# Whole-layer passes over three groups of tokens, with the expert work of finished tiles placed inside the next group's steps

## The chip, the core and the metric

One NeuronCore of a Trainium2 chip runs the whole program in one launch. The engines are TensorE (PE, matrix products), VectorE (DVE), ScalarE (ACT), GpSimd (POOL) and SyncE (SP); SP and ACT issue plain transfers, POOL issues the indirect ones (gathers), and all of these go through the core's 16 DMA engines. On-chip memory is SBUF, with PSUM as the place where PE writes its products. The metric is device time in microseconds (us), the median of several executions. Everything is float32.

## The reference

One layer of a streaming encoder, for 512 tokens of one prompt and 16 new tokens of each of 8 running streams: 640 tokens of width 1024, five tiles of 128.

```
xn = rmsnorm(x)
q, k, v, c, gates = split(xn @ w_in)           # widths 1024, 1024, 1024, 2048, 2048
A  = differential attention(rms(q), rms(k), v) # 8 heads, two softmax maps each
     -> rmsnorm per head -> w_attn_out
C  = GLU(c) -> causal depthwise conv, 31 taps -> LayerNorm -> swish -> w_conv_out
h  = x + (sigmoid(g_a) * A + sigmoid(g_c) * C) @ w_out
y  = h + PEER(rmsnorm(h))
```

PEER, for each token and each of 8 heads: a query product with `w_pq`, scores against 2 x 128 sub-keys, the 16 best of 128 on each side, the 16 best of the 256 pair sums, a softmax over these 16 (`g`), and then

```
u   = expert_u[idx];  act = gelu(dot(u, xt))
out = sum over heads and ranks of  g * act * expert_v[idx]
```

`idx` selects among 16,384 experts. A row of `expert_u` and of `expert_v` is 4 KB each, and 640 tokens x 8 heads x 16 ranks = 81,920 row pairs are fetched. Keys, values and the last 30 convolution inputs are outputs too.

## The kernel before

The program is four stages, each a block of its own with a queue per engine, and each ends before the next starts. They work on all 640 tokens.

- `project` (lines 160 to 482): norm, and the products with `w_in` for GLU (L317, L319), q, k and v (L281). Convolution taps run on POOL (L235, L237) and DVE (L448).
- `attend` (lines 483 to 850): the rest of the taps on DVE (L832), attention of the streams (L611 to L629) and of the prompt (L642 to L660).
- `merge` (lines 857 to 1108): gates, output products (L931, L932, L985), the second norm.
- `retrieve` (lines 1109 to 1434): the scores of PEER, and the experts.

In `retrieve` a gather (L1167) fetches 128 rows of 8 KB, one expert (its u and v halves) for each token of a tile, into one of `UV_RING` = 7 buffers. There are 5 tiles x 8 heads x 16 ranks = 640 gathers. DVE takes the dot product of the u half with the tokens (L1415), and ACT takes gelu of two dots at a time (L1318). DVE multiplies by the softmax weight (L1428). ACT makes a diagonal 128x128 matrix of the result (L1327), and PE multiplies it with the v half in two 128x512 products that accumulate in PSUM (L1248). Each gather raises `v_used` by one, and gather g waits for `v_used` = g - 6, so that a buffer goes back to the ring by itself. DVE's selection for the step after the next (`top`, L1351 to L1393) is cut into five parts that stand between the dots. PE's query products of the prompt (L1226) stand between the expert products of the first tile. Each engine's order is written out by hand. Gathers start only when the first selection is done, late in the program.

Of the kernel before, what the change touches and what calls it, by code (L numbers as in the profile page):

```python
# [18 lines left out]
PT = PROMPT // P  # L34
# [12 lines left out]
K_COL, V_COL, C_COL, G_COL = D, 2 * D, 3 * D, 5 * D  # L47
WCH = 256
# [3 lines left out]
UV_RING = 7  # L52
AHEAD = 2
U_LEN = HIST + PROMPT + STREAMS * (HIST + NEW)
US = HIST + PROMPT


C_GMIX, C_BGATE, C_BDW, C_GCLN, C_BCLN, C_GFFN, C_GSUB = 0, 8, 24, 32, 40, 48, 56
C_M, C_NM, C_SEL, C_DW = 57, 58, 59, 59 + 2 * HEADS - 1
COLS = C_DW + DT * TAPS  # L60

R_GQ, R_GK, R_LAM, R_IOTA, R_GFFN = 0, DH, 2 * DH, 6 * DH, 6 * DH + TOPK
ROWS = R_GFFN + D


class Chain:

# [11 lines left out]
    def restart(self):  # L79

        self.settled()
        self.eng.sem_clear(self.sem)
        self.n = 0

class Memory:


    def __init__(self, nc, ctx):
        def sb(name, shape, dt=F32):
            return ctx.enter_context(nc.sbuf_tensor(name, shape, dt))

        slab_a = sb("slab_a", [P, DT * TOK])
        slab_d = sb("slab_d", [P, DT * TOK])
        slab_e = sb("slab_e", [P, DT * TOK])
        slab_qk = sb("slab_qk", [P, 2 * DT * TOK])
        slab_u = sb("slab_u", [P, DT * U_LEN])
        self.slab_u = slab_u  # L100
        self.slab_w = slab_w = sb("slab_w", [P, 9216])
        self.work = sb("work", [P, 8192])
        self.cols = cols = sb("cols", [P, COLS])
        self.rows = sb("rows", [P, ROWS])
        self.ident = sb("ident", [P, P])
        self.ones = sb("ones", [P, P])
        self.lam = sb("lam", [P, 16])
        self.small = sb("small", [P, 64])
        self.psum = ctx.enter_context(nc.psum_tensor("psum", [P, 8, 512], F32))

        self.v_stored = ctx.enter_context(nc.semaphore("v_stored"))
        self.cache_in = [ctx.enter_context(nc.semaphore(f"cache_in{s}")) for s in range(2)]
        self.pair_landed = [ctx.enter_context(nc.semaphore(f"pair_landed{s}")) for s in range(4)]

        channels = lambda s: s[:, :].rearrange("p (c t) -> p c t", c=DT)
        tiles = lambda s: s[:, :].rearrange("p (i n) -> p i n", i=TILES)
        self.xnT, self.h = channels(slab_a), tiles(slab_a)
        self.v, self.mT = tiles(slab_d), channels(slab_d)
        self.oT, self.xn2 = channels(slab_e), tiles(slab_e)
        self.qkT = slab_qk[:, :].rearrange("p (g t) -> p g t", g=2 * HEADS)  # L120
        self.scores = slab_qk[:, :].rearrange("p (n k) -> p n k", k=2 * NKEYS)
        self.scores_ig = slab_qk[:, :].rearrange("p (i g k) -> p i g k", i=TILES, g=2 * PH)
        self.uT = slab_u[:, :].rearrange("p (c t) -> p c t", c=DT)
        self.yT = self.uT[:, :, 0:TOK]

        self.acc_p = slab_e[:, 0:PROMPT]
        self.acc_s = self.work[:, 7168:8192].rearrange("p (c n q) -> p c n q", c=DT, n=STREAMS)

        self.wk = [slab_w[:, s * DT * WCH:(s + 1) * DT * WCH].rearrange("p (c n) -> p c n", c=DT) for s in range(2)]
        self.wu = [slab_w[:, s * D:(s + 1) * D].rearrange("p (c n) -> p c n", c=DT) for s in range(8)]  # L130
        self.wo = [slab_w[:, s * 4 * D:(s + 1) * 4 * D].rearrange("p (c n) -> p c n", c=DT) for s in range(2)]

        self.cache = [slab_w[:, b:b + 3072] for b in (6144, 3072)]

        self.w_pair = [self.work[:, 2688 + s * D:2688 + (s + 1) * D].rearrange("p (c n) -> p c n", c=DT) for s in range(4)]
        self.pair_keys = [self.work[:, 6784 + s * P:6912 + s * P] for s in range(4)]
        self.w_dw = cols[:, C_DW:C_DW + DT * TAPS].rearrange("p (c k) -> p c k", c=DT)

    def col(self, c, j=0):

        return self.cols[:, bass.ds(c + j, 1)]


def by_channels(w, c0, n):

    return w.rearrange("(c p) n -> p c n", p=P)[:, :, bass.ds(c0, n)]


def columns_of(t):

    return t[:, 0:PROMPT], t[:, PROMPT:TOK]


def tile_columns(place):

    i = (place - 1) % TILES
    return slice(i * P, (i + 1) * P)


def project(nc, ctx, m, xT, w_in, cols_d, rows_d, ident_d, ck_T, cv, cc_T, k_p, k_s, v_p, v_s, c_p, c_s):  # L160

    def sem(name):
        return ctx.enter_context(nc.semaphore(name))

    consts_in, hist_in = sem("consts_in"), sem("hist_in")
    xT_in = [sem(f"xT_in{k}") for k in range(DT // 2)]
    w_landed = [sem("w_landed0"), sem("w_landed1")]
    ones_set, hist_zero = sem("ones_set"), sem("hist_zero")
    sq_ready, sq_used = sem("sq_ready"), sem("sq_used")
# [169 lines left out]
    def _(act):  # L339
        for c in range(DT):  # L340
            act.wait_ge(xT_in[c // 2], 16)
            if c >= 2:
                act.wait_ge(sq_used, c - 1)
# [1151 lines left out]
```

## Time and profile before

| what | value |
|---|---|
| median of 3 runs | 2887.75 us (2885.31 to 2889.22) |
| the profiled execution | 2882.89 us, span 2881.1 us |
| PE busy, share of the span | 2394.5 us, 83% |
| DVE busy | 1673.0 us, 58% |
| ACT busy | 636.0 us, 22% |
| POOL busy | 979.8 us, 34% |
| DMA bytes, mean rate | 758.32 MB, 263 GB/s |
| granted PE clock, mean | 0.924 of 2.4 GHz |

The span is the time from the first to the last instruction of the profiled execution. Busy shares are means over stages that are limited by different things, so each stage has to be read by itself. PE's records are modelled at their ends: a float32 product leaves two records that overlap, and its price is the distance from start to start, or the length of a run divided by its number. A granted clock of 1.00 is 2.4 GHz, 0.50 is 1.2 GHz, and a value between the two is a mean over a stretch that had both.

### The profile page before, as it was taken

The page shows a single profiled execution, that of the slowest core. Times are in us where ns is not written, and L with a number is a line of the kernel's source. Part 1 is how long each engine was busy: PE and PEld are TensorE (multiplying, and loading weights), DVE is VectorE, ACT ScalarE, POOL GpSimd, SP SyncE. Part 2 cuts the span into 40 slices and gives each one's busy share as a digit, 9 for nine tenths or more (in the row PEclk, how much of TensorE's full clock was granted, in tenths as well). Part 3 has the DMA queues.
Part 4 walks back from the last instruction along what each step waited for, and adds up shares of the span by engine and source line. Part 5 has one row for each costly group of instructions (what it writes and reads, how often), then busy time and mean ns, then how long its engine had stood idle before and what let it go on. Part 6 is the DMA issues. An engine that isn't in the chain of part 4 may idle for free.

```text
span 2881.1 us, 25046 instructions
## 1 busy us (share of the span) xinstructions
PE 2394.5 (83%) x7336; PEld 1262.5 (44%) x7336; DVE 1673.0 (58%) x3888; ACT 636.0 (22%) x1737; POOL 979.8 (34%) x842
## 2 busy tenths in 40 slices
PE   8987578899999999699998787777777777777776
PEld 4566367677555555444443232223332322322332
DVE  1058987775310001466666677767777677667764
ACT  1011010233210102232322222222222222222222
POOL 0069950200000000144443444444434444444442
PEclk9999789666799999899999999999999999999999
DMA  4241112100222230899998999999999999999998
GB/s 122 58 60 44 44 51 89 40 31 32 59 59 58 58 128 9 271 407 409 409 406 335 422 416 410 420 387 421 415 415 398 405 418 421 412 388 419 413 415 353
DMA packets 212654, 758.32 MB, mean 263 GB/s; under 512 B 21824, under 2 KB 123072, under 8 KB 130624
## 3 DMA queue, kind: packets, MB, share of 16 engines
q0 software_dynamic: 93504, 674.86, 57.7%
q1 hardware_dynamic: 116160, 79.55, 9.4%
q10 hardware_dynamic: 2880, 2.62, 0.3%
q8 instruction: 47, 0.77, 0.1%
q14 instruction: 63, 0.52, 0.0%
HBM read 748.00 MB, written 8.97 MB: 263 GB/s over the span
## 4 chain that ended last, share of the span: by engine, by line
DMA 28%; PE 21%; DVE 8%; issue 2%; ACT 2%; POOL 0%; SPq 0%; POOLq 0%; DVEq 0%; ACTq 0%
DMA slab_w<-in_exp_uv,work 17%; PE psum L1248 17%; DMA slab_u<-in_exp_uv,work 10%; DVE psum L1415 3%; PE psum L1226 3%; ACT work L1327 1%; DMA work<-in_sk_T 1%; PE psum L1198 1%; DVE work L1428 1%; DVE work L1391 1%; DVE work L1388 0%; PE psum L1235 0%; DVE work L1354 0%; DVE work L1355 0%; POOL slab_w L1167 0%
## 5 line engine op out<-in xcount | busy, mean ns | idle before, releaser
L1248 PE MATMUL psum<-slab_w,work 128*128 128x512 f32 x1468 | 719.1, 629 | 193.1 <-ACT work L1327 176.6
L1167 POOL DMA_INDIRECT slab_w<-in_exp_uv,work x367 | 405.8, 1106 | 1065.9 <-PE psum L1248 568.2
L1248 PE MATMUL psum<-slab_u,work 128*128 128x512 f32 x1092 | 530.9, 622 | 139.7 <-ACT work L1327 124.1
L1248 PEld LDWEIGHTS psum<-slab_w,work 128*128 128x128 f32 x1468 | 280.7, 199 | 609.5 <-issue 325.6
L1167 POOL DMA_INDIRECT slab_u<-in_exp_uv,work x273 | 310.7, 1138 | 395.8 <-PE psum L1248 385.3
L1248 PEld LDWEIGHTS psum<-slab_u,work 128*128 128x128 f32 x1092 | 205.7, 196 | 443.6 <-issue 234.0
L1415 DVE CUSTOM_DVE_ANT_0 psum<-slab_w,slab_u 128x1024 f32<-128x1024 f32 x184 | 227.0, 1233 | 202.5 <-DMA slab_w<-in_exp_uv,work 201.5
L1327 ACT ACTIVATE work<-ident,work 128x128 f32<-128x128 f32 x640 | 223.8, 394 | 341.7 <-DVE work L1428 329.6
L1415 DVE CUSTOM_DVE_ANT_0 rows<-slab_w,slab_u 128x1024 f32<-128x1024 f32 x183 | 224.0, 1224 | 97.0 <-DMA slab_w<-in_exp_uv,work 61.3
L1415 DVE CUSTOM_DVE_ANT_0 psum<-slab_u 128x1024 f32<-128x1024 f32 x136 | 167.7, 1233 | 152.0 <-DMA slab_u<-in_exp_uv,work 151.3
L1318 ACT ACTIVATE work<-work 128x2 f32<-128x2 f32 x320 | 65.1, 204 | 848.7 <-DVE work L1415 848.6
L281 PE MATMUL psum<-slab_w,slab_a 128*128 128x256 f32 x960 | 235.6, 407 | 2.0 <-DVE slab_u L431 1.9
L281 PEld LDWEIGHTS psum<-slab_w,slab_a 128*128 128x128 f32 x960 | 195.7, 207 | 32.2 <-DVE slab_u L431 2.1
L1415 DVE CUSTOM_DVE_ANT_0 rows<-slab_u 128x1024 f32<-128x1024 f32 x137 | 168.0, 1226 | 43.4 <-DMA slab_u<-in_exp_uv,work 40.9
L1081 DVE TENSOR_TENSOR work<-psum,work 128x512 f32<-128x512 f32 (+1 forms) x32 | 14.2, 486 | 242.8 <-ACT work L1028 242.8
L317 PE MATMUL psum<-slab_a,slab_w 128*128 128x512 f32 x256 | 132.6, 600 | 7.0 <-DVE slab_a L424 7.0
L448 DVE SCALAR_TENSOR_TENSOR work<-slab_u,cols,work 128x512 f32<-128x512 f32 x120 | 128.9, 1074 | 15.4 <-DVE work L448 14.4
L931 PE MATMUL psum<-slab_a,slab_w 128*128 128x512 f32 x256 | 131.1, 594 | 0.0
L1226 PE MATMUL psum<-slab_d,work 128*128 128x512 f32 x256 | 130.7, 592 | 0.0
L235 POOL TENSOR_TENSOR work<-slab_u,cols 128x1024 f32<-128x1024 f32 (+1 forms) x60 | 98.2, 1636 | 4.5
L1428 DVE SCALAR_TENSOR_TENSOR work<-work,small 128x2 f32<-128x2 f32 x320 | 70.5, 220 | 50.3 <-ACT work L1318 46.4
L291 PE MATMUL psum<-ident,work 128*128 128x128 f32 x80 | 19.6, 331 | 79.4 <-DVE work L469 79.4
(212 smaller groups left out, 2751.1 us busy)
## 6 DMA issues: line engine op xcount, KB each, us to landing
slab_w<-in_w_in SPq DMA_DIRECT2D x32, 512.0 KB, 4.0
work<-in_w_pq SPq DMA_DIRECT2D x32, 512.0 KB, 8.0
slab_w<-in_w_in SPq DMA_DIRECT2D x12, 1024.0 KB, 5.1
slab_w<-in_exp_uv,work POOLq DMA_INDIRECT x367, 10.0
slab_u<-in_exp_uv,work POOLq DMA_INDIRECT x273, 10.0
slab_w<-in_ck_T SPq DMA_DIRECT2D x8, 512.0 KB, 3.6
slab_w<-in_cv SPq DMA_DIRECT2D x8, 512.0 KB, 4.5
slab_w<-in_w_ao SPq DMA_DIRECT2D x8, 512.0 KB, 5.2
```

The source lines that it names most:

```text
L235: nc.gpsimd.tensor_tensor(product, u, w, ALU.mult).then_inc(s_tap, 1)
L281: last = nc.tensor.matmul(psum[:, i, 0:WCH], xnT[:, c, i * P:(i + 1) * P], wk[s][:, c, :], start=(c == 0), stop=(c == DT - 1))
L317: nc.tensor.matmul(psum[:, glu[s][part], :], w, xnT[:, k, 0:PROMPT], start=(k == 0), stop=(k == DT - 1))
L448: nc.vector.scalar_tensor_tensor(acc, u, w, acc, ALU.mult, ALU.add).then_inc(tap, 1)
L931: nc.tensor.matmul(psum[:, t[part], :], w, a, start=(k == 0), stop=(k == DT - 1))
L1167: nc.gpsimd.indirect_dma_start(out=uv[g % UV_RING], out_offset=None, in_=exp_uv, in_offset=bass.IndirectOffsetOnAxis(ap=idx[n % 4][:, k:k ...
L1226: made = nc.tensor.matmul(psum[:, 2 + s, :], w_pair[slot][:, k, :], m.mT[:, k, 0:PROMPT], start=(k == 0), stop=(k == DT - 1))
L1248: last = nc.tensor.matmul(psum[:, s, :], diag[k % 4], uv[g % UV_RING][:, D + s * 512:D + (s + 1) * 512], start=(h == 0 and k == 0), stop=( ...
L1318: nc.scalar.activation(a_act[s][:, pair], a_dot[s][:, pair], ACT.Gelu_apprx_tanh).then_inc(acted, 1)
L1327: nc.scalar.activation(diag[k % 4], m.ident[:, :], ACT.Copy, scale=wt[s][:, k:k + 1]).then_inc(diag_ready, 1)
L1415: nc.vector.tensor_tensor_reduce(junk[k % 2], uv[g % UV_RING][:, 0:D], xs, 1.0, 0.0, ALU.mult, ALU.add, a_dot[s][:, k:k + 1]).then_inc(dot ...
L1428: nc.vector.scalar_tensor_tensor(wt[s][:, pair], ex[s][:, pair], er[:, s:s + 1], a_act[s][:, pair], ALU.mult, ALU.mult).then_inc(w_ready, 1)
```

## The change

One block replaces the four stages. The tokens are taken in three groups: the 128 tokens of the streams, then the first and the second 256 of the prompt. Each group passes through the whole layer. Weights lie in 48 blocks of 1 MB, of which three fit (`W_RING`), and SP reads all 48 again for each group. One function, `walk`, sets the order of the work, and each engine runs its own part of that order.

The experts are taken in units of four gathers, called a quad here. A gather now holds four ranks for each of 32 tokens, not one rank for each of 128. A quad is four DVE dots (L1207), one gelu (L867), four ACT copies that scale a 128x32 matrix `gi` (mask times softmax weight, L873), and eight PE products of a 128x32 stationary matrix with 512 columns (L645), written to the four 32-partition parts of two PSUM banks. The 32 quads of a tile are 160 in all. `Weave` places them among the steps of the next group in proportion to written costs: quads 0 to 31 (first tile) from the first group's query passes on, 32 to 95 from the second group's, 96 to 159 from the third's, of which 46 stand after everything else. At a place `quad(i)`, DVE does the dots of quad i, while ACT and PE do the gelu, copies and products of quad i - 1. `v_used` goes up once per quad, and gather n waits for `v_used` = (n - 7) // 4 + 1.

All convolution taps are on DVE (L998, L1001), the square roots and reciprocals of the norms are taken on replicated rows (L678, L919), and small PE products (L632) move the indices and weights into the 32-token layout. The two normed rows of a tile go to DRAM and come back at tile starts (L830, L832, L879).

```diff
+T_OF = (STREAMS * NEW, 256, 256)
+GLU, QK, V, MERGE, OUT, PQ, BLOCKS = 0, 8, 16, 20, 36, 40, 48
+W_RING = 3
 UV_RING = 7
+QUADS = TILES * PH * 4
...
+class Weave:
+    def open(self, last, total):
+        self.first, self.last, self.total, self.spent = self.i, last, total, 0.0
+
+    def pay(self, cost):
+        self.spent += cost
+        due = self.first + int((self.last - self.first) * self.spent / self.total)
+        while self.i < min(due, self.last):
+            self.quad(self.i)
+            self.i += 1
...
+COST_QUERY = (11.0, 22.0, 22.0)
+COST_ATTEND = (3.0, 6.0, 8.0)
...
+        for s in range(18 + (g > 0)):
+            attend(g, s)
+            some_taps()
+            pay(COST_ATTEND[g])
...
+        for it in range(PH + 2):
+            if it < PH:
+                query(g, it)
+            if 1 <= it <= PH:
+                for t in range(NT[g]):
+                    top(g, t, it - 1)
+            if it >= 2:
+                for t in range(NT[g]):
+                    spread(g, t, it - 2)
...
+            if it >= 2:
+                weave.pay(COST_QUERY[g])
+            elif g > 0:
+                weave.pay(COST_QUERY[g])
+    weave.close()
+    quad(QUADS)
...
+        for n in range(W_RING, GROUPS * BLOCKS):
+            g, b = divmod(n, BLOCKS)
+            sp.wait_ge(blk_ps, n - W_RING + 1)
...
+                if i >= UV_RING:
+                    pool.wait_ge(v_used, (i - UV_RING) // 4 + 1)
...
+        def quad(i):
+            i -= 1
...
+            pe.wait_ge(diag_ready, i + 1)
...
+            for s in range(2):
+                for j in range(4):
+                    last = nc.tensor.matmul(psum[32 * j:32 * j + 32, s, :], wst[i % 2][:, j, :], uv[(4 * i + j) % UV_RING][:, D + s * 512:D + (s + 1) * 512],
+                                            start=(i % 32 == 0), stop=(i % 32 == 31))
+            last.then_inc(v_used, 1)
...
+                act.wait_ge(dots, 4 * k + 4)
+                nc.scalar.activation(a_act[k % 2], a_dot[k % 2], ACT.Gelu_apprx_tanh).then_inc(acted, 1)
...
+                for j in range(4):
+                    last = nc.scalar.activation(wst[k % 2][:, j, :], gi[head % 2][:, 4 * j + k % 4, :], ACT.Copy, scale=a_act[k % 2][:, j:j + 1])
+                last.then_inc(diag_ready, 1)
...
+            for j in range(4):
+                n = 4 * i + j
+                dve.wait_ge(uv_landed[n % UV_RING], 16 * (n // UV_RING + 1))
+                row = uv[n % UV_RING][:, 0:D]
+                nc.vector.tensor_tensor_reduce(row, row, xs[:, j, :], 1.0, 0.0, ALU.mult, ALU.add, a_dot[i % 2][:, j:j + 1]).then_inc(dots, 1)
...
-                if g >= UV_RING:
-                    pool.wait_ge(v_used, g - UV_RING + 1)
...
-                for s in range(2):
-                    last = nc.tensor.matmul(psum[:, s, :], diag[k % 4], uv[g % UV_RING][:, D + s * 512:D + (s + 1) * 512],
-                                            start=(h == 0 and k == 0), stop=(h == PH - 1 and k == TOPK - 1))
-                last.then_inc(v_used, 1)
...
-                elif q <= 5 and n + AHEAD < STEPS:
-                    top(n + AHEAD, q - 1)
```

How the orders stand, at the two places that matter below. First ACT between two selections, before: L1318 is gelu of two dots, L1327 makes a diagonal, L1269 is the softmax exponential.

```order
L1318 ACTIVATE work<-work 128x2 [waits dots]
L1327 ACTIVATE work<-ident,work 128x128 [waits v_used,w_ready]
L1327 ACTIVATE work<-ident,work 128x128 [waits v_used]
L1269 ACT_TABLE_LOAD
L1269 ACTIVATE work,small<-work,small 128x16 [waits best_ready]
L1318 ACT_TABLE_LOAD
L1318 ACTIVATE work<-work 128x2 [waits dots]
```

And ACT in a query pass of the second group after the change: L857 is the softmax exponential (two tiles), L867 and L873 are a quad's gelu and copies.

```order
L853 ACTIVATE work<-psum 128x512 [waits best_ready,aux_ps]
L857 ACT_TABLE_LOAD [waits sc_ready]
L857 ACTIVATE work,small<-work,small 128x16 [waits best_ready] x2
L867 ACT_TABLE_LOAD
L867 ACTIVATE small<-small 128x4 [waits dots]
L873 ACTIVATE wst<-gi,small 128x32 [waits v_used,gi_ready,acted]
L873 ACTIVATE wst<-gi,small 128x32 x3
L867 ACTIVATE small<-small 128x4 [waits dots]
L873 ACTIVATE wst<-gi,small 128x32 [waits v_used,gi_ready,acted]
L873 ACTIVATE wst<-gi,small 128x32 x3
```

Before, pairs of dots were handled throughout a selection; now the gelus of a pass stand together behind the exponentials of both tiles, which wait for both selections (`best_ready`).

PE before, in the first tile of `retrieve`: L1248 are expert products, L1226 query products.

```order
L1248 MATMUL psum<-slab_u,work 128x512 [waits uv_landed4,diag_ready]
L1248 MATMUL psum<-slab_u,work 128x512
L1226 MATMUL psum<-slab_d,work 128x512
L1248 MATMUL psum<-slab_u,work 128x512 [waits uv_landed5,diag_ready]
L1248 MATMUL psum<-slab_u,work 128x512
L1226 MATMUL psum<-slab_d,work 128x512
```

PE after, in the GLU of the second group: L399 are one weight block's products, L645 a quad's.

```order
L399 MATMUL psum<-xn,w 128x256 [waits blk_act,w_landed1]
L399 MATMUL psum<-xn,w 128x256 x15
L645 MATMUL psum<-uv,wst 32x512 [waits diag_ready]
L645 MATMUL psum<-uv,wst 32x512 x7
L399 MATMUL psum<-xn,w 128x256 [waits blk_act,w_landed2]
L399 MATMUL psum<-xn,w 128x256 x15
L399 MATMUL psum<-xn,w 128x256 [waits blk_dve,w_landed0]
L399 MATMUL psum<-xn,w 128x256 x15
L645 MATMUL psum<-uv,wst 32x512 [waits diag_ready]
L645 MATMUL psum<-uv,wst 32x512 x7
```

The expert products moved from a stage of their own to between the weight blocks of another group, four gathers at a time.

## Rows read from the trace of the kernel before

**Rows 1.** windows by stage: us, busy per engine (instructions), PEclk, DMA share, GB/s.

```profile
24.00:165.00 141.00, 140.29 (x512) 78.08 (x512) 11.60 (x21) 6.03 (x16) 0.00 (x0) 0.99 0.20 54
...
502.00:733.00 231.00, 214.94 (x1168) 173.76 (x1168) 148.42 (x368) 70.20 (x262) 30.07 (x49) 0.65 0.10 35
733.00:1058.00 325.00, 322.58 (x1152) 176.62 (x1152) 49.94 (x78) 42.33 (x64) 0.00 (x0) 0.97 0.21 58
...
1208.00:1560.00 352.00, 347.47 (x888) 159.04 (x888) 230.65 (x608) 98.98 (x261) 155.32 (x128) 0.99 1.00 396
1560.00:2881.00 1321.00, 993.84 (x2056) 391.73 (x2056) 913.22 (x2362) 335.81 (x927) 554.26 (x506) 0.95 0.98 405
```

**Rows 2.** page part 3, DMA queues: packets, MB, share of 16 engines.

```profile
q0 software_dynamic: 93504, 674.86, 57.7%
q1 hardware_dynamic: 116160, 79.55, 9.4%
```

**Rows 3.** chain of waits, 2293 to 2310 us, last tiles: start, us, what.

```profile
2293.30 3.71 PE psum L1248 x8
2297.02 0.26 issue
2297.28 1.99 POOL slab_u L1167
...
2299.57 10.07 DMA slab_u<-in_exp_uv,work
...
2309.66 1.23 DVE psum L1415
```

**Rows 4.** timeline, first tile: start, us, engine line op, [idle before <-releaser].

```profile
1208.04 0.69 ACT L1327 ACTIVATE work<-ident,work 128x128 f32<-128x128 f32 x2 [0.75 <-DVE work L1428]
...
1212.34 1.74 POOL L1167 DMA_INDIRECT slab_w<-in_exp_uv,work  x1 [41.05 <-PE psum L1248]
...
1218.73 1.23 DVE L1415 CUSTOM_DVE_ANT_0 psum<-slab_w,slab_u 128x1024 f32<-128x1024 f32 x1 [1.53 <-DMA slab_w<-in_exp_uv,work]
...
1219.88 0.14 DVE L1415 DVE_READ_ACCUMULATOR2_ANT work<- 128x1 f32 x1
...
1220.06 0.20 ACT L1318 ACTIVATE work<-work 128x2 f32<-128x2 f32 x1 [3.27 <-DVE work L1415]
```

**Rows 5.** chain of waits in two PE runs: start, us, what, instructions.

```profile
1160.54 1.79 PE psum L1198 x16
...
1212.07 0.86 PE psum L1226 x2
```

**Rows 6.** timeline of PE, stream attention: start, us, line, tile, shapes, instructions.

```profile
570.60 0.45 PE L611 MATMUL psum<-slab_w,work 128*32 128x128 f32 x8
570.84 0.25 PE L612 MATMUL psum<-work 128*32 128x16 f32 x8
...
584.68 0.68 PE L611 MATMUL psum<-slab_w,work 128*32 128x128 f32 x8
585.11 0.33 PE L612 MATMUL psum<-work 128*32 128x16 f32 x8
```

**Rows 7.** windows of PE at that place: us, busy, PEclk, DMA share, GB/s.

```profile
584.00:586.00 2.00, 2.00 (x24) 0.50 0.04 8
```

**Rows 8.** DVE by line and form: ns min/median/max or mean, count.

```profile
L421 DVE RECIPROCAL work<-work x1: 4154/4154/4154, 18.7 to 18.7; 128x640 f32<-128x640 f32 x1
...
L817 DVE SCALAR_TENSOR_TENSOR work<-work,small x32: 334/555/753, 513.0 to 719.6; 128x128 f32<-128x128 f32 x8, 128x256 f32<-128x256 f32 x8, 128x384 f32<-128x384 f32 x8, 128x512 f32<-128x512 f32 x8
...
L799 DVE TENSOR_REDUCE small<-psum 128x2 f32<-128x1024 f32 x8 | 9.7, 1215 | 0.1
```

**Rows 9.** timeline of DVE, start of one selection and of the next.

```profile
1153.84 0.49 DVE L1351 MAX8 work<-work 128x8 f32<-128x128 f32 x2 [15.20 <-ACT work L1298]
...
1162.16 0.48 DVE L1351 MAX8 work<-work 128x8 f32<-128x128 f32 x2
```

**Rows 10.** ACT by line and form: busy us, mean ns.

```profile
L1318 ACT ACT_TABLE_LOAD x40 | 51.3, 1283 | 0.7
```

More of the change, by code:

```diff
@@ L33 @@
 TILES = TOK // P
-PT = PROMPT // P
 CHUNK = 64
@@ L83, in restart @@
         self.n = 0
[L88 to L141, printed above, removed]
@@ L144, in by_channels, with __init__, close @@
[L144 to L160, printed above, removed]
+class Weave:
+    def __init__(self, quad):
+        self.quad, self.i = quad, 0
+    def open(self, last, total):
[6 more added lines that the diff above has]
+            self.i += 1
+    def close(self):
+        while self.i < self.last:
+            self.quad(self.i)
+            self.i += 1
@@ new lines, in attend, with lnsum @@
+        def attend(g, k):
+            if g == 0:
+                attend_streams(k)
+            else:
+                attend_prompt(g, k)
+        def lnsum(g):
+            a = AUX * g + 9
+            pe.wait_ge(tap, DT * TAPS * (g + 1))
+            if g == 0:
+                pe.wait_ge(s_done, 16)
+            aux_free(a)
+            for j in range(DT):
+                last = nc.tensor.matmul(aux(a)[:, 0:T_OF[g]], ones, y[g][:, j, :], start=(j == 0), stop=(j == DT - 1))
+            last.then_inc(aux_ps, 1)
@@ L338, in _, with conv @@
+        def conv(g, first, end):
+            pass
+        walk(norm, glu, qk, values, attend, conv, lnsum, onorm, lnsq, merge, out, rows, query, top, spread, quad)
     @block.scalar
     def _(act):
[L340 to L343, printed above, removed]
-            nc.scalar.activation(sq[c % 2], xnT[:, c, :], ACT.Square).then_inc(sq_ready, 1)
-        act.wait_ge(var_ready, 2)
-        nc.scalar.activation(std, rB, ACT.Sqrt).then_inc(std_ready, 1)
@@ L404, in _, with conv @@
+        def conv(g, first, end):
+            if end == DT * TAPS and g == 2:
+                act.wait_ge(tail_kept, 2)
+                act.dma_start(c_p, tail[:, :]).then_inc(c_stored, 16)
+        walk(norm, glu, qk, values, attend, conv, lnsum, onorm, lnsq, merge, out, rows, query, top, spread, quad)
     @block.vector
@@ L1447, in lay_out, with program @@
+        walk(norm, glu, qk, values, attend, conv, lnsum, onorm, lnsq, merge, out, rows, query, top, spread, quad)
+def program(nc, *args):
+    with ExitStack() as ctx:
+        encoder(nc, ctx, *args)
 def lay_out(inp):
```

2060 lines of the change are left out of this document (947 added, 1113 removed).

## The prediction

> **What bounds the kernel now.** I read the windows by stage first, then the DMA queues, then the chain of waits late in the run. The windows show two programs one behind the other [rows 1]. Until 1208 us PE is the busy engine (140 of 141 us in the GLU, 323 of 325 in the merge) and DMA is nearly idle (share 0.10 to 0.21). From 1208 on DMA is full: share 1.00, then 0.98, at 396 and 405 GB/s. The gathers move 674.86 MB of the traffic [rows 2]. That is 1.054 MB each; at 405 GB/s a gather costs 2.60 us and four cost 10.4. The 640 gathers take 2881 - 1208 = 1673 us, 2.61 each. Nothing that is cheaper on an engine helps there; only an earlier start of the gathers does, and 1208 us of nearly idle DMA is what the change could win.
>
> The late chain shows how the ring is held together [rows 3]: products end, 0.26 us later POOL issues, the gather lands 10.07 us after the issue, a dot of 1.23 follows. That trip is long, but seven buffers return to the ring one by one, so several trips overlap and DMA stays full.
>
> **The change, part by part.** *The ring.* The fourth gather of quad i, number 4i+3, waits for `v_used` = i, so for all products of quad i-1. It needs landing and dot before quad i can have its gelu, copies and products, and these free the fourth gather of quad i+1. So consecutive quads form one loop with nothing that overlaps, however many buffers there are. Its length from rows:
> - products done to issue 0.26 [rows 3];
> - issue to the dot's start with an empty queue: 1218.73 - 1212.34 = 6.39 [rows 4]; with a full one 10.07 [rows 3];
> - one dot 1.23 and its accumulator read 0.14; gelu 0.20 [rows 4];
> - four copies of 128x32: two of 128x128 take 0.69 [rows 4], so four cost at most 1.4; I take 1.1, since a column count of a quarter can't cost more;
> - eight products of 512 columns. One alone costs 0.86 from start to start and one of 128 costs 1.79/8 = 0.22 [rows 5]. Before, four 32-wide products of 128 columns (8 records) gave way to the next line after 570.84 - 570.60 = 0.24, where one behind the other they would need 0.89; so the four run side by side [rows 6]. Two rounds of 0.86 with a start each: 2.0 us. In the same code at 1.2 GHz [rows 7] it was 585.11 - 584.68 = 0.43 [rows 6], so 3.8 us there.
>
> The sum is 0.26 + 6.39 + 1.37 + 0.20 + 1.1 + 2.0 = 11.3, with gaps 11.4 us; 13.2 at half clock. The DMA needs only 10.4 for the four gathers, so a run of quads is bound by the loop, not by DMA.
>
> The Trainium skill, TensorE: Matmul & The Clock Gate, section "Measured speedup vs the span model", gives 2.38 times for three column tiles. By it eight products would cost about 8 x 0.86 / 3, an estimate of 2.3 us; the trace's 0.24 against 0.89 says nearly four.
>
> *The base, without quads.* GLU: 140.29 us for 640 tokens and 16 column blocks of 8 contractions is 1.71 ns for a column [rows 1], so one weight block (16 products) costs 7.0 us for 256 tokens and 3.5 for 128. The 1 MB of weights for it lands in 2.6 us of DMA time. Each of the 48 blocks is read two times more than before: 96 x 1.05 = 101 MB, 249 us of DMA. DMA then has 675 + 80 + 101 MB, 2110 us of work, less than the time that comes out below, so I cost it at nothing. DVE: a reciprocal costs 4.154/640 = 6.5 ns an element and a tap is 0.33 for 128 columns and, between 0.33 and 0.75, about 0.48 for 256 [rows 8]. A selection costs 1162.16 - 1153.84 = 8.32 us [rows 9].
> - A 256-group: GLU 8 x 7.0 = 56; q and k 8 x 8.5 = 68 (DVE: reciprocal of 512 columns 3.3, two scalings 1.0, eight taps 3.8, gaps); v 4 x 7.5 = 30; attention 19 steps, where DVE has eight taps and about 2.3 us of softmax work, 6.1 each = 116, and with twice the keys (reduction 1.22 [rows 8]) 7.2 each = 137; merge 16 x 7.0 = 112; output 28; norms 40; row norm 14; the first query passes with the first selections 50. That makes 514 and 535.
> - The first group until its gathers start: half the blocks, and 18 stream steps of about 6.5: start 20, GLU 28, q and k 40, v 14, attention 117, norms 25, merge and output 70, rows 7, query 15 to 20, together 340.
> - Selections left: 7 x 8.32 = 58 in the first group, 14 x 8.32 = 116 in the second and in the third.
>
> Base: 340 + 58 + 514 + 116 + 535 + 116 = 1679 us.
>
> *The quads in the steps.* 114 stand before the tail, counted in the order of `walk`.
> - 39 stand in 18 query passes, two or three to a pass. ACT's gelu of the last quad stands behind both exponentials, so behind DVE's two selections. Only then does its loop close, and two loops run in series after the selections: 22.8 less what the next pass's start covers, about 21. 18 x 21 + 3 thirds x 11.4 = 412 us. Table loads of 1.28 us [rows 10] lie twice in each pass, beside DVE's work.
> - 4 alone in the first group's passes: dots 4 x 1.23, 4.9, and 2 of waiting: 28.
> - 21 in attention: dots 4.9; ACT's place is reached before DVE's, but table load, gelu, copies, products and 6.4 of gather outlast the taps by about 5: 21 x 9.9 = 208.
> - 10 in q and k: 10 x 8 = 80 by the same count, since DVE has less to do.
> - 40 in steps that PE bounds: 2.0 of products each, the dots beside PE, 1.5 for late ones: 140.
>
> Sum 868. *The tail*: 46 quads alone, 11.4 at full clock and 13.2 at half; PE is busy for 2 to 4 us of each loop, so I take 12.5: 575. The trace shows 1.2 GHz inside the stream attention (mean 0.65 over that stage [rows 1]), where short products alternate with waits.
>
> The Trainium skill, the same page, section "HAM oscillation — how this bites in real kernels", describes a loop of short matmul bursts between DMA waits that runs at the half rate in every burst; by it the tail is 46 x 13.2 = 607, an estimate. That speaks against the change; the 0.65 agrees as far as it goes.
>
> Five reloads of the token rows and the end: 27. Total 1679 + 868 + 575 + 27 = 3149 us of span. The profiled execution is 1.8 us over its span and the median 4.9 over that: 3155. That is 9% more than before: gathers start 870 us earlier, and the loop and the dots on a full DVE take more than that back.
>
> **Rivals.**
> *The loop is covered* (faster). If the products of quad i-1 end 10 us or more before DVE comes to quad i, only engine time counts: dots on DVE in 74 quads 363, products 40 x 2 = 80, tail at DMA speed 46 x 10.4 = 478: 1679 + 443 + 478 + 27 + 7 = 2634. For it: the quads in fronts have on average 1339/114 = 11.7 us of base work each, about one loop. Against it: the gelu of i-1 stands at the place of quad i on ACT, so the spread doesn't start the loop early. It decides once half of the 520 us of waits is hidden (below 2888).
> *Longer loops.* Weights and other gathers share the 16 DMA engines, and landing full is 10.07 against 6.39; with PE at half clock a loop has 5.4 more. On the 106 quads of passes, attention and tail, half of that is 286: 3440; all of it 572: 3727. For it: SP reads blocks all through the fronts. Against it: a queue that empties once a loop.
> *Products one behind the other.* Then a quad has 6.9 of PE and not 2.0: 4.9 on 146 quads, 715: 3870. Rows 6 speak against it; those products have 128 columns, not 512.
> *DMA still decides.* 340 and 2110 less the small part moved by then: about 2400. It needs a full queue in all steps, which the loop forbids.
>
> **Chances and range.** Forecast as it stands (2930 to 3330) 0.50; covered, in full or by more than half, 0.24; longer loops 0.19; products in series 0.04; DMA 0.01; within 0.2% (about what a measurement can tell) 0.02. Faster: covered and DMA, 0.25. Slower 0.73. The range takes in most of the covered cases and the half of the longer loops: 2700 to 3500. Its own range for the forecast is 2930 to 3330, from 11.4 to 13.2 us in the tail and a wait of 3 to 7 us in attention.
>
> **What would show it.** Right: in the profile after, the last 575 us have some 12.5 us for each four gathers, DMA at about 340 GB/s, POOL waiting there for PE L645, DVE L1207 waiting for a gather once per quad, and a granted clock well below 0.9. In query passes two such waits follow each two selections. The eight products of a quad take some 2 us at full clock. Gathers start near 340 us. Wrong: DMA above 390 GB/s in passes and tail (then the loop is covered), products of 7 us (in series), or a DVE that hardly waits in the fronts, where the time would have to lie in the base.

## The result

The changed kernel takes 3347.33 us (median of 4 runs, 3343.84 to 3349.71) against 2886.71 us for the kernel before on the same chips: ratio 1.1594, 95% interval 1.1573 to 1.1614. It is 16% slower. The forecast was slower, 3155 us, range 2700 to 3500.

The windows of the kernel after, cut at the forecast's borders (us; busy time of PE, PEld, DVE, ACT, POOL with instructions; PEclk; DMA share; GB/s). The stretches are: up to the first gather; the first group's query passes; the second group up to its passes; its passes; the third group up to its passes; its passes; the tail.

```profile
0.00:360.00 360.00, 274.58 (x1997) 252.71 (x1998) 180.02 (x555) 62.00 (x164) 2.63 (x7) 0.80 0.49 181
360.00:485.00 125.00, 44.21 (x418) 29.24 (x418) 73.68 (x274) 23.68 (x58) 18.89 (x19) 0.63 0.64 229
485.00:1119.00 634.00, 435.62 (x1982) 312.93 (x1978) 364.60 (x722) 153.78 (x359) 110.62 (x104) 0.81 0.65 250
1119.00:1484.00 365.00, 132.37 (x1075) 66.42 (x1076) 216.00 (x713) 58.99 (x158) 76.10 (x73) 0.63 0.62 237
1484.00:2339.00 855.00, 525.09 (x2386) 336.19 (x2388) 474.83 (x883) 214.18 (x476) 196.62 (x180) 0.77 0.73 285
2339.00:2740.00 401.00, 136.57 (x1103) 64.48 (x1092) 226.35 (x726) 54.98 (x160) 90.37 (x84) 0.61 0.62 235
2740.00:3346.00 606.00, 165.60 (x740) 27.34 (x736) 234.29 (x379) 53.48 (x230) 193.99 (x181) 0.57 0.84 321
```

Where the kernel before had DMA at 0.98 to 1.00 for its last 1673 us [rows 1], DMA is now at 0.62 to 0.73 through 2380 us of woven steps and at 0.84 in the tail. In none of these windows is it full. PE's granted clock, 0.95 to 0.99 in the expert stage before, is 0.57 in the tail. The queues (packets, MB, share of 16 engines):

```profile
q0 software_dynamic: 92160, 671.13, 51.8%
q1 hardware_dynamic: 27040, 170.32, 13.4%
q10 hardware_dynamic: 7024, 27.85, 2.6%
```

The gathers move what they did [rows 2]; the plain transfers grew by 116 MB (q1 by 91, and q10 by 25, from 2.62 before), of which 101 MB are weights read again.

The loop of one quad in the tail (timeline: start, us, engine, line, what it waited for):

```profile
3009.16 1.52 POOL L375 DMA_INDIRECT uv<-in_exp_uv,idx  x1 [7.50 <-PE psum L645]
...
3015.27 1.23 DVE L1207 CUSTOM_DVE_ANT_0 uv<-uv,xs 128x1024 f32<-128x1024 f32 x1 [2.56 <-DMA uv<-in_exp_uv,idx]
...
3016.54 0.20 ACT L867 ACTIVATE small<-small 128x4 f32<-128x4 f32 x1 [11.38 <-DVE small L1207]
3016.78 0.96 ACT L873 ACTIVATE wst<-gi,small 128x32 f32<-128x32 f32 x4
...
3017.79 3.64 PE L645 MATMUL psum<-uv,wst 128*32 128x512 f32 x16 [8.93 <-ACT wst L873]
...
3021.74 1.53 POOL L375 DMA_INDIRECT uv<-in_exp_uv,idx  x1 [6.99 <-PE psum L645]
```

Read it from the top: POOL issues the late gather at 3009.16 after 7.5 us of waiting for products (the gather issued here is the fourth of the next quad), its dot starts 6.11 us later, gelu 1.27 later, the copies, then the products at 3017.79 for 3.64 us; at 3021.74 POOL issues the next. That is 12.6 us for four gathers. Over the tail the median from one quad's products to the next is 12.46 us. And the waits (engine and line, for whom, us in total, times, longest):

```profile
POOL uv L375 <- PE psum L645: 2068.6, 158, 57.5
...
PE psum L645 <- ACT wst L873: 1014.6, 129, 28.4
DVE uv L1207 <- DMA uv<-in_exp_uv,idx: 1003.3, 398, 21.1
```

These are the three stations of the ring: gathers wait for products, products for copies, dots for gathers.

One query pass of the second group, with two quads (timeline; L1127 opens a selection):

```profile
1280.80 1.23 DVE L1207 CUSTOM_DVE_ANT_0 uv<-uv,xs 128x1024 f32<-128x1024 f32 x1 [1.84 <-DMA uv<-in_exp_uv,idx]
...
1283.66 0.49 DVE L1127 MAX8 work<-work 128x8 f32<-128x128 f32 x2 [1.63 <-ACT work L853]
...
1292.45 0.49 DVE L1127 MAX8 work<-work 128x8 f32<-128x128 f32 x2
...
1299.26 0.20 ACT L867 ACTIVATE small<-small 128x4 f32<-128x4 f32 x1
...
1302.06 3.65 PE L645 MATMUL psum<-uv,wst 128*32 128x512 f32 x16
...
1306.00 1.11 POOL L375 DMA_INDIRECT uv<-in_exp_uv,idx  x1 [26.14 <-PE psum L645]
...
1311.85 1.23 DVE L1207 CUSTOM_DVE_ANT_0 uv<-uv,xs 128x1024 f32<-128x1024 f32 x1 [5.54 <-DMA uv<-in_exp_uv,idx]
...
1314.36 3.64 PE L645 MATMUL psum<-uv,wst 128*32 128x512 f32 x16 [8.65 <-ACT wst L873]
...
1324.55 1.23 DVE L1207 CUSTOM_DVE_ANT_0 uv<-uv,xs 128x1024 f32<-128x1024 f32 x1 [2.73 <-DMA uv<-in_exp_uv,idx]
...
1327.39 0.49 DVE L1127 MAX8 work<-work 128x8 f32<-128x128 f32 x2 [1.61 <-ACT work L853]
```

The last dot of the pass before starts at 1280.80. Its gelu runs at 1299.26, behind the exponentials of both selections. Then products for 3.65 us, the late gather at 1306.00, its dot at 1311.85, products at 1314.36 for 3.64, and the last dot of this pass at 1324.55: two loops behind two selections. The next pass's selection begins at 1327.39, 43.7 us after this one's; over the passes with two quads it is about 43.

### The profile page after: what moved, and what is told of

The parts are those of the page before. It is cut to its first block, busy times and chain, and to the rows that moved or that the text cites. A ratio compares the mean times of both kernels' runs of the same rounds, so it can differ in the third digit from the quotient of the medians.

```text
span 3346.5 us, 27403 instructions
## 1 busy us (share of the span) xinstructions
PE 1714.0 (51%) x9684; PEld 1089.3 (33%) x9684; DVE 1769.8 (53%) x4247; ACT 621.1 (19%) x1604; POOL 689.2 (21%) x646
## 3 DMA queue, kind: packets, MB, share of 16 engines
q0 software_dynamic: 92160, 671.13, 51.8%
## 4 chain that ended last, share of the span: by engine, by line
PE 42%; DMA 23%; DVE 21%; ACT 8%; issue 5%; ACTq 0%; POOL 0%; DVEq 0%; SPq 0%; POOLq 0%
DMA uv<-in_exp_uv,idx 20%; PE psum L399 20%; PE psum L645 15%; DVE y L1001 4%; DVE uv L1207 4%; ACT wst L873 3%; PE psum L406 3%; DMA xs<-hx 2%; ACT L867 2%; DVE rz L919 1%; ACT small L867 1%; DVE small L1041 1%; DVE work L1161 1%; DVE work L1157 1%; DVE work L1130 1%
## 5 line engine op out<-in xcount | busy, mean ns | idle before, releaser
L1207 DVE CUSTOM_DVE_ANT_0 uv<-uv,xs 128x1024 f32<-128x1024 f32 x640 | 771.4, 1224 | 1004.5 <-DMA uv<-in_exp_uv,idx 1003.3
L375 POOL DMA_INDIRECT uv<-in_exp_uv,idx x640 | 687.0, 1073 | 2632.9 <-PE psum L645 2068.6
L645 PE MATMUL psum<-uv,wst 128*32 128x512 f32 x2560 | 531.5, 975 | 1023.1 <-ACT wst L873 1014.6
L399 PE MATMUL psum<-xn,w 128*128 128x256 f32 (+1 forms) x3072 | 607.9, 359 | 17.2 <-DMA w<-in_wts 7.5
L399 PEld LDWEIGHTS psum<-xn,w 128*128 128x128 f32 x3072 | 527.6, 201 | 147.9 <-issue 82.8
L645 PEld LDWEIGHTS psum<-uv,wst 128*32 128x32 f32 x2560 | 92.1, 150 | 1357.7 <-ACT wst L873 1155.5
L1001 DVE SCALAR_TENSOR_TENSOR y<-u,cols,y 128x256 f32<-128x256 f32 x480 | 232.6, 485 | 18.0 <-DVE kT L964 1.4
L867 ACT ACTIVATE small<-small 128x4 f32<-128x4 f32 x160 | 32.8, 205 | 988.4 <-DVE small L1207 987.4
L632 PE MATMUL psum<-rows,consts 128*32 128x8 f32 x1280 | 21.6, 193 | 285.9 <-DVE idx L1180 283.7
L873 ACT ACTIVATE wst<-gi,small 128x32 f32<-128x32 f32 x640 | 153.2, 310 | 5.3 <-ACT small L867 0.2
L919 DVE RECIPROCAL rz<-rz 128x256 f32<-128x256 f32 (+2 forms) x54 | 112.2, 2077 | 43.9 <-ACT rz L678 40.5
L632 PEld LDWEIGHTS psum<-rows,consts 128*32 128x32 f32 x1280 | 19.4, 136 | 295.9 <-DVEq L1173 272.9
L1001 DVE SCALAR_TENSOR_TENSOR y<-v,cols,y 128x128 f32<-128x128 f32 x240 | 84.3, 351 | 9.1 <-DVE kT L964 0.7
L399 PE MATMUL psum<-qo,w 128*128 128x256 f32 (+1 forms) x384 | 73.5, 344 | 0.0
L399 PE MATMUL psum<-y,w 128*128 128x256 f32 (+1 forms) x384 | 73.5, 344 | 0.0
L857 ACT ACTIVATE work<-work,small 128x16 f32<-128x16 f32 x40 | 12.3, 308 | 305.7 <-DVE work L1149 305.7
## 6 DMA issues: line engine op xcount, KB each, us to landing
uv<-in_caches SPq DMA_DIRECT2D x7, 1024.0 KB, 12.5
```

The source lines that it names most:

```text
L375: nc.gpsimd.indirect_dma_start(out=uv[i % UV_RING], out_offset=None, in_=exp_uv, in_offset=bass.IndirectOffsetOnAxis(ap=idx[k % IDX_RING][ ...
L399: last = nc.tensor.matmul(bank(n)[:, part * T:(part + 1) * T], wslot[n % W_RING][:, k, part * P:(part + 1) * P], halves_of[part][:, k, :], ...
L632: last = nc.tensor.matmul(spread_ps[n % 2][32 * a:32 * a + 32, j, :, :], ident[:, 32 * j:32 * j + 32], by_rank[:, a, :, :], start=True, st ...
L645: last = nc.tensor.matmul(psum[32 * j:32 * j + 32, s, :], wst[i % 2][:, j, :], uv[(4 * i + j) % UV_RING][:, D + s * 512:D + (s + 1) * 512] ...
L867: nc.scalar.activation(a_act[k % 2], a_dot[k % 2], ACT.Gelu_apprx_tanh).then_inc(acted, 1)
L873: last = nc.scalar.activation(wst[k % 2][:, j, :], gi[head % 2][:, 4 * j + k % 4, :], ACT.Copy, scale=a_act[k % 2][:, j:j + 1])
```

## The experiments

Each was one profiled run beside a run of the kernel before, where nothing else is said. "After" is the changed kernel. The runs are from several chips, and the kernel before took 2875.17 to 2890.48 us on them; a difference of some 15 us between two single runs shows nothing.

**All quads behind the fronts.** How long are the fronts without a quad in them?

```diff
-                weave.open((32, 96, QUADS)[g], after)
+                weave.open(0 if g + 1 < GROUPS else QUADS, 1e9)
```

(Besides, `weave.close()` at the same place goes, and DVE waits at a group's first tap until the rows of earlier tiles are stored.)

> All 160 quads stand behind the last group's front, none inside a step. Theory (the fronts' base was right, about 1680 us, plus half-clock and waits from the quads themselves): three fronts of some 1700 us in all, then 160 loops of 12.5 us and five reloads, 2030: about 3730. Rival (the base itself is longer, because weight blocks are read per group and steps wait for each other): the fronts take 1850 us or more without a single quad in them, total 3880 or more.

Measured 3881.58 us. The windows of the two query stretches (second and third group, from the first query product on) and of the 160 quads:

```profile
873.00:1103.00 230.00, 93.28 (x850) 76.60 (x850) 138.12 (x626) 22.75 (x61) 0.00 (x0) 0.68 0.12 45
1566.00:1795.00 229.00, 87.05 (x832) 72.59 (x831) 136.43 (x625) 17.54 (x50) 0.00 (x0) 0.67 0.13 38
1795.00:3880.00 2085.00, 573.54 (x2560) 95.46 (x2560) 816.67 (x1325) 186.02 (x800) 681.18 (x633) 0.56 0.85 325
```

The tail takes 2085 us, 55 more than expected; its loop is the expected one (median 12.53 us). The fronts end at 1795 us, 115 above the forecast's 1680 but short of the rival's 1850, so neither expectation held, though the total is the rival's. The 115 us lie in the query passes: 230 and 229 us, where the forecast had 50 + 116 = 166 (the first of the two windows also holds the next group's norm). PE is busy for 93 of 230 us there and DVE for 138, so neither fills the stretch. The timeline shows a pass start:

```profile
955.84 0.61 PE L630 MATMUL psum<-rows,consts 128*32 128x8 f32 x32 [16.91 <-DVE idx L1181]
956.38 9.83 PE L397 MATMUL psum<-xn,w 128*128 128x256 f32 x32
...
966.24 0.60 ACT L842 ACTIVATE work<-psum 128x512 f32<-128x512 f32 x1 [14.10 <-PE psum L397]
966.74 0.59 ACT L851 ACTIVATE work<-psum 128x512 f32<-128x512 f32 x1
...
967.36 0.49 DVE L1128 MAX8 work<-work 128x8 f32<-128x128 f32 x2 [10.60 <-ACT work L851]
```

DVE has stood for 10.60 us when the selection begins, because ACT copied the scores at 966.74 behind a copy of the next query product, and that product ran on PE until 966.2. PE's spread products of an older head stood before it (L630), and the second of them waited 16.91 us for DVE, which does its part only behind both selections. So the query product, 9.83 us here, was not beside DVE's selections but behind them.

**The order inside a pass, with all quads behind.** Scores are copied first, the spread stands ahead of the selections, and the query product behind them.

```diff
-            if it < PH:
-                query(g, it)
             if 1 <= it <= PH:
-                for t in range(NT[g]):
-                    top(g, t, it - 1)
+                fetch(g, it - 1)
             if it >= 2:
                 for t in range(NT[g]):
                     spread(g, t, it - 2)
+            if weave.i % 32 != 1:
+                weave.flush()
+            if 1 <= it <= PH:
+                for t in range(NT[g]):
+                    top(g, t, it - 1)
+            if it < PH:
+                query(g, it)
```

> The same order, with all quads behind the last front, against the unwoven kernel of 3882 us, whose passes took 25.6 us where two selections take 17.6. Theory (PE's query product stood behind spread products that waited for both selections): passes fall to some 18 us, 18 passes x 7.5 and a little in the first group: 3720 to 3760. Rival (the pass waits for the copies and the chain of small steps): over 3840.

Measured 3763.57 us, 118 less than the unwoven kernel. The same two stretches:

```profile
873.00:1044.00 171.00, 104.07 (x850) 85.29 (x849) 137.63 (x627) 22.59 (x60) 0.00 (x0) 0.71 0.17 61
1507.00:1679.00 172.00, 93.89 (x832) 78.55 (x832) 135.87 (x625) 17.73 (x50) 0.00 (x0) 0.73 0.18 51
```

171 and 172 us, near the forecast's 166, and the fronts end at 1679 us, as the forecast had it. So the base is right once PE's query product is really beside the selections. Its parts are right within some 20 us only (the third group up to its passes took 463 us for a forecast of 485), and that they cancel so well is luck.

**The same order in the woven kernel.** Besides, `flush` puts gelu and products of a pass's last quad ahead of the next selections.

> The order inside a query pass alone: scores copied to SBUF first, then the spread of the head before, then gelu and products of the pass's last quad, then the two selections, then the next query product, then the quads. Theory (in a pass DVE's selections stand behind a chain of PE's query product and of a loop that waits for ACT's exponentials): one of the two loops of a pass runs beside the selections, 43 us a pass fall to 34 to 37 over 18 passes: 3190 to 3240 in all. Rival (DVE and landing bound the pass, the order does not matter): 3330 to 3360.

Measured 3222.57 us, 125 less than after and inside its expectation. Where the second group's pass begins:

```profile
1211.71 0.48 DVE L1145 MAX8 work<-work 128x8 f32<-128x128 f32 x2
...
1247.77 0.47 DVE L1145 MAX8 work<-work 128x8 f32<-128x128 f32 x2
...
1247.90 3.57 PE L661 MATMUL psum<-uv,wst 128*32 128x512 f32 x16 [0.36 <-ACT wst L889]
```

The products of the last quad now start 0.13 us after the selection, so one of the two loops of a pass runs beside the selections, and a pass takes 36.1 us.

**No lag between dots and products.** ACT and PE handle quad i at its own place.

```diff
-            i -= 1
-            if i < 0:
+            if i == QUADS:
                 return
             pe.wait_ge(diag_ready, i + 1)
```

(ACT's part is moved in the same way.)

> ACT and PE handle quad i at its own place instead of at the place of quad i+1; ring and tail stay. Theory (the gelu of a quad stands behind the next steps' work on ACT, so its loop starts late): the loop then runs beside the next step; per query pass one of two loops is hidden (18 x 9), and 5 us at each of 21 places in attention: about 3080, tail unchanged at 12.5 us a quad. Rival (what the fronts lose is DVE time and contention, not the late start): less than 60 us gained, or a loss since ACT and PE now wait for the dots: 3290 to 3400.

Measured 3761.44 us, 414 slower. Neither expectation held; the direction was the rival's. In the merge of the second group:

```profile
1066.53 0.20 ACT L881 ACTIVATE small<-small 128x4 f32<-128x4 f32 x1 [10.60 <-DVE small L1206]
...
1067.78 3.64 PE L644 MATMUL psum<-uv,wst 128*32 128x512 f32 x16 [7.12 <-ACT wst L887]
...
1071.35 8.20 PE L399 MATMUL psum<-xn,w 128*128 128x256 f32 x32
```

PE stands 7.12 us for a quad whose dots came only after PE's own block, then does its products, and only then the next block. A step now holds a block and a whole chain one behind the other, some 25 us where 16 was enough. The lag of the changed kernel was not the fault; it keeps PE and ACT out of the chain. What was wrong in a pass was what stood in the lag.

**Eight gather buffers, and its control.** Eight with two weight buffers, against seven with two.

```diff
-W_RING = 3
-UV_RING = 7
+W_RING = 2
+UV_RING = 8
```

> Eight gather buffers instead of seven, paid for with two weight buffers instead of three: the fourth gather of quad i then waits for quad i-2 and not i-1. Theory (a loop without overlap through the ring): tail falls from 12.5 us a quad to the DMA's 10.4 to 10.6 (-90), the second loop of a pass and the waits in attention shrink: about 2950 in all. Rival (the ring does not bind; gathers are slow for other reasons): tail stays within 0.5 us of 12.5 and the total moves by less than 60, up or down by the weight buffers.

> Two weight buffers, seven gather buffers: the control for the run with eight. Theory: a block lands in some 7 us and is wanted each 7 to 14 us, so some steps wait: 0 to 60 us slower, 3350 to 3410. Rival (weights are a bottleneck of the fronts): over 100 us slower.

Measured 3158.36 and 3394.84 us: 236 us for the eighth buffer. The control costs 48 against after, inside its expectation. The tails from quad 115 on, first eight and then seven buffers:

```profile
2624.00:3130.00 506.00, 160.11 (x712) 26.39 (x708) 223.98 (x365) 51.16 (x220) 190.60 (x176) 0.57 0.96 371
```

```profile
2801.00:3366.00 565.00, 159.02 (x713) 26.34 (x708) 224.50 (x366) 51.16 (x220) 192.09 (x176) 0.56 0.87 333
```

506 against 565 us, DMA 0.96 against 0.87. A quad takes 11.2 us (median) and not 12.5; neither the expected 10.6 nor the total of 2950 was reached. The ring's loop is shown to be one of the two losses, in the tail and in the steps (the other 177 us).

**Less weight traffic.** Groups two and three read 64 KB of each block.

```diff
-            sp.dma_start(w_r[:, (n % W_RING) * 2048:(n % W_RING + 1) * 2048], wts[b]).then_inc(w_landed[n % W_RING], 16)
+            cols_n = 2048 if n < BLOCKS else 128
+            sp.dma_start(w_r[:, (n % W_RING) * 2048:(n % W_RING) * 2048 + cols_n], wts[b][:, 0:cols_n]).then_inc(w_landed[n % W_RING], 16)
```

> The second and third group read 64 KB instead of 1 MB for each weight block, so they compute with other weights. Theory (weights read per group lie beside other work): 0 to 40 us less, 3305 to 3350. Rival (re-read weights delay gathers and steps): 95 MB less at 405 GB/s, up to 235 us less, below 3200.

Measured 3311.48 us, 36 less. Tokens choose other experts then, but the gathers move the same 671.13 MB. 94 MB of DMA, 233 us at 405 GB/s, were nearly all beside other work, as costed.

**Keeping PE busy in the tail.**

```diff
             last.then_inc(v_used, 1)
+            if i >= 114:
+                for s in range(5):
+                    nc.tensor.matmul(psum[:, 3, :], ident, w_r[:, 0:512], start=True, stop=True)
```

> Behind the products of each quad from number 114 on, five more 128x512 products whose result is not used. Theory (the loop of the tail holds 3.64 us of products at half clock): if they raise the granted clock, a quad's products take 2.0 us and a loop 10.9 instead of 12.5: some 70 us less, 3275. Rival (the loop is bound by gather and DVE): no change of the loop; if the clock stays at half, 8.6 us of added products fill PE's idle 8.9 and nothing changes or the loop grows by up to 1 us.

Measured 3335.04 us, 12 less, which is no difference between single runs; the median loop went from 12.46 to 12.35. The tail's window and one quad:

```profile
2747.00:3306.00 559.00, 363.44 (x1140) 113.56 (x1142) 223.88 (x363) 51.15 (x220) 186.71 (x176) 0.80 0.89 335
```

```profile
3007.66 1.92 PE L645 MATMUL psum<-uv,wst 128*32 128x512 f32 x16 [3.75 <-ACT wst L876]
...
3009.52 4.56 PE L650 MATMUL psum<-w,consts 128*128 128x512 f32 x10
```

The mean clock rose from 0.57 to 0.80, but in the wrong places: only 2 of 46 quads had products of 1.92 us, and 40 took over 3. The added products were over before the next quad's began. So the price of the half clock in the loop was not measured; inconclusive.

**Order and ring together.** Eight buffers and three weight buffers; two scratch rows share the attention scratch to pay for it.

> The new pass order together with eight gather buffers and all three weight buffers (two scratch rows share the space of the attention scratch, which pays for the eighth buffer). Theory (two separate losses, the ring's loop and the pass's chain): the gain of the ring, about 235 against its control, and the 125 of the order add up but for the loop that both remove in a pass (some 80): about 3060. Rival (both remove the same waits): no better than 3130.

Measured 2969.30 us, 378 less than after and 90 better than expected. One pass and the start of the next:

```profile
1212.15 0.48 DVE L1145 MAX8 work<-work 128x8 f32<-128x128 f32 x2
...
1241.87 0.48 DVE L1145 MAX8 work<-work 128x8 f32<-128x128 f32 x2
```

The two losses are separate: 236 and 125 us add up to 361. A pass of two quads takes 29.7 us here: 17.6 of selections and the dots, with no wait for a gather.

**Three quads in a pass.**

```diff
-COST_QUERY = (11.0, 22.0, 22.0)
+COST_QUERY = (11.0, 42.0, 42.0)
...
-                after = 160.0 * 64 / 16
+                after = 896.0
```

> As the run before, and three quads in a query pass instead of two, fewer in the steps between (tail 43 instead of 46). Theory (with eight buffers a pass is bound by DVE: two selections 17.6 and 4.9 a quad, beside 10.4 of DMA a quad): a pass of three takes 33 to 36 us, the fronts shrink by a quad's 7 us where one is taken out: 2880 to 2990, near the kernel before. Rival (the loop still binds inside a pass): a third quad costs 11 us or more in a pass and the time stays at that of the run before.

Measured 3039.99 us (ratio to the kernel before 1.0550, 1.0530 to 1.0571), 71 slower than with two. The third quad of a pass:

```profile
1321.36 0.21 ACT L883 ACTIVATE small<-small 128x4 f32<-128x4 f32 x1 [3.39 <-DVE small L1231]
...
1327.38 1.23 DVE L1231 CUSTOM_DVE_ANT_0 uv<-uv,xs 128x1024 f32<-128x1024 f32 x1 [6.06 <-DMA uv<-in_exp_uv,idx]
...
1336.92 0.20 ACT L883 ACTIVATE small<-small 128x4 f32<-128x4 f32 x1 [13.89 <-DVE small L1231]
```

The gelu of the second quad comes at 1321.36, that of the third at 1336.92, 15.6 us later: the eight buffers hold two quads, so the third one's gathers start only when the first's products are done (POOL issues the first of them at 1321.62, 0.3 us after these products end). A pass takes some 44.4 us for 29.4, not the expected 33 to 36. The rival's mechanism held, and the time is worse than it said.

**Gelu before the step, products right behind it.** Outside the passes, ACT ends the last quad before its own step and PE right after it.

```diff
+    def early(self):
+        if self.acted < self.i:
+            self.gelu(self.acted)
+            self.acted += 1
...
         for j in range(DT):
+            weave.early()
             glu(g, j)
...
     def pay(self, cost):
+        if self.ended < self.acted:
+            self.flush()
```

> The run with the new pass order, eight gather and three weight buffers (2969 us), and in every step outside the passes ACT does the gelu and copies of the last quad before the step's own work and PE its products right behind the step, not at the place of the next quad. Theory (with eight buffers, the place of a quad's products still sets when its buffers go back; in GLU steps PE waits 3 us for a gelu that stands behind a sigmoid): 3 us at 8 quads in GLU, 3 at 21 in attention, some at q and k and tile starts, so 2860 to 2900, about the kernel before. Rival (ACT then stands in wait for dots before it serves its step, as in the run without the lag): 2980 or slower.

Measured 2912.81 us (4 runs; ratio 1.0104, 1.0087 to 1.0121), 56 less, and 13 short of the expected 2860 to 2900. At tile starts DVE still waits. The wait, and windows of the tail in its course and at the tile start in it:

```profile
DVE gi L1247 <- DMA xs<-hx: 110.2, 5, 28.0
```

```profile
2500.00:2520.00 20.00, 7.28 (x32) 1.19 (x32) 8.63 (x14) 2.09 (x9) 6.44 (x6) 0.59 0.97 384
2530.00:2545.00 15.00, 0.00 (x0) 0.00 (x0) 0.00 (x0) 0.00 (x0) 1.47 (x2) 0.50 1.03 276
```

DMA is full in both, but moves 276 and not 384 GB/s while the rows (four transfers of 4 KB pieces, each into 32 partitions) share it with gathers. What in these transfers costs the rate was not separated.

**Token rows ahead of the gathers.**

```diff
+                if tile >= 1 and i % (TOPK * PH) == 4:
+                    pool.wait_ge(xs_in, 64 * (tile + 1))
```

> The run before (2913 us), and POOL holds the fifth gather of each later tile until that tile's token rows have landed. Theory (at the four later tile starts the rows share the DMA engines with eight gathers, the dots wait 20 to 28 us for them and DMA then runs dry for some 10 us while the first products are made): rows land some 10 us sooner, 4 x 8 to 10 us less: 2870 to 2885, level with the kernel before or a little below. Rival (DMA has the same bytes to move before the dots go on, and the held gathers come late instead): 2905 to 2920.

Measured 2894.53 us (6 runs against 10 of the kernel before; ratio 1.0038, 1.0024 to 1.0052), 18 less than the run before, half of what was expected. The waits for the rows:

```profile
POOL uv L405 <- DMA xs<-hx: 88.8, 4, 23.9
...
DVE gi L1249 <- DMA xs<-hx: 69.7, 5, 26.3
```

DVE's went from 110.2 to 69.7 us, and POOL's hold takes their place in part. This is the best version: 13.5% under the changed kernel, and still 0.4% above the kernel before. No version was faster than the kernel before.

## Why the prediction was right or wrong

The direction and the mechanism were right, and the time lies in the stated range. It is 17 us above the narrower 2930 to 3330 of the forecast itself.

The ring's loop was forecast at 11.4 us, 13.2 at half clock, 12.5 as a mean; the trace has 12.46. The tail with its reloads was 602 and is 606. This close hit is in part luck: the 12.5 stood for a tail with both clocks, but all 46 quads took 3.34 to 3.64 us for their products, so PE was at half clock in most or all of each. Where the sum had 13.2 for that, its terms were each a little too long: landing 6.39 for 6.1, products 3.8 for 3.64, copies 1.1 for 0.96. The eighth buffer, which opens the loop, gave 236 us, and the rivals "covered" and "DMA still decides" fell with DMA at 0.6 to 0.8. Of "longer loops" the half clock held, and the landing of 10.07 us did not.

Products one behind the other fell too: at full clock a quad's eight products take 1.92 us, where eight alone would take 6.9. So four run nearly side by side also at 512 columns. The Trainium skill (TensorE: Matmul & The Clock Gate, "Measured speedup vs the span model") gives 2.38 times for three column tiles. The prediction divided by three on it and had an estimate of 2.3 us; with 2.38 itself the estimate would be 2.9. The trace with four column tiles has 6.9 / 1.92 = 3.6 times.

The Trainium skill (TensorE: Matmul & The Clock Gate, "HAM oscillation — how this bites in real kernels") describes bursts that each start at the half rate after a wait. The tail agrees with it: 0.57 granted in the mean, and no burst at 1.92 us.

The size was off by 197 us of span, 3149 against 3346. By stretch: first group 485 for 426 (+59), second group 999 for 973 (+26), third 1256 for 1148 (+108), tail +4. The term that was mis-sized is the one on query passes, "39 stand in 18 query passes ... about 21. 18 x 21 + 3 thirds x 11.4 = 412" together with "Selections left: 7 x 8.32". The forecast has 16.6 + 21 = 37.6 us for a pass of two quads; the pass shown above has 43.1 from products to products, 30.8 + 12.3. In the two windows of passes this makes 365 for 305 us and 401 for 339, and the first group's passes took 125 us for 86: together 161 of the 197. Three things in it:
- A selection takes 8.78 us by itself (967.36 to the next at 976.14 in the unwoven run), since the softmax step is now inside it.
- "Less what the next pass's start covers" was nothing: both loops stand whole behind the selections, each at half clock, 12.3 us and not 11.4.
- PE's query product was taken to lie beside the selections, and stands in front of them. Without quads that cost 115 us over two groups, as the two runs on the pass order show. With quads most of it lies beside the second loop's gathers, and little is left: the last dot starts at 1324.55 for 1.23 us, and the selection at 1327.39.

So the 125 us of the new order are not an error of the forecast's sum but time that the written order gave away.

The rest, 36 us, is a sum of both signs: the first gather went out at 360 us and not 340, the second group up to its passes took 634 us for 668, the third 855 for 809, and the tail 4 more. In GLU steps a quad cost 6.7 us (two blocks with a quad take 20.6, one 13.7), not 3.5, because the products wait some 3 us for a gelu that stands behind a sigmoid on ACT, and then take 3.4 us and not 2.0; over 8 quads this is 26 us. That the early gelu helped (56 us, with the attention) fits this. The forecast has 9.9 us for a quad in attention. In the second group the trace has 74 us over 8 quads from v to merge (214 us, 140 without quads), 9.3 each; in the third 188 over 16 with a tile start among them, 11.7 each. What remains was not split further.

One reason that I gave myself after the result was wrong: that the lag of gelu and products behind the dots is the loss as such. Taking it away cost 414 us.

Why does even the mended kernel not win what the idle DMA promised? In the last run, gathers start at 350 us where DMA was full from 1208 on before. But the second group has only one tile's 32 quads to fetch before its passes, and DMA's share is 0.71 from 450 to 1033 us. The dots cost DVE 4.9 us a quad in steps that DVE bounds. Five tile starts cost DVE 110.2 us of waiting in the run before, 22 each, with 276 GB/s at the one shown. That sum is read from the traces, not tried by an experiment of its own.

## What to carry to other kernels

A ring of buffers that is released in batches overlaps only if it holds two whole batches: seven buffers and batches of four made one serial loop of 12.5 us where DMA needs 10.4, and the eighth buffer was worth 236 us. When work of one stage is woven into another by a fixed order for all engines, follow for each woven unit the whole circle through every engine, and see what stands in each queue between its stations: the same work, reordered in two places, gave 125 and 56 us, and taking all of the distance between its stations away cost 414. Before weaving, price the front without the woven work by a run or from its waits; a product "beside" a selection needs a check of what is ahead of it in its own queue.

## What the runs showed of the hardware

- In the tail little else is under way when a quad's fourth gather (128 rows of 8 KB) is issued: in the loop shown at 3009.16, when the third one's dot had started at 3008.64. Its dot starts 5.5 to 6.8 us after the issue, but for one at a tile start. With a full queue a gather took 10.07 us to land [rows 3].
- Four 32-column stationary matrices run nearly side by side with 512 columns: eight float32 products in 1.92 us at full clock, 3.64 at half.
- Five added products per loop raised the mean granted clock from 0.57 to 0.80, and still the next burst began at half in most loops.
- While 2 MB of token rows (4 KB pieces, four transfers of 32 partitions each) landed beside gathers, DMA moved 276 GB/s at a share of 1.03, against 384 at 0.97 with gathers alone.
